# Neighbourhood attention: the score products of two heads alternate strip by strip

**Profile.** How to read it: one execution, slowest core, us unless ns; L and a number is a source line. 1 busy time by engine, 2 the same in 40 slices (tenths; PEclk the granted TensorE clock), 3 DMA queues, 4 the chain that set the end, 5 groups by cost and what they waited for, 6 DMA issues and landing times.

```text
span 2063.5 us, 20578 instructions
## 1 busy us (share of the span) xinstructions
PE 1934.4 (94%) x8184; PEld 972.2 (47%) x8184; DVE 739.8 (36%) x1579; ACT 386.6 (19%) x770; POOL 268.6 (13%) x366
## 2 busy tenths in 40 slices
PE   8999999999999999999996999999798999979896
PEld 4688844445565445446553434343243434334333
DVE  2356676634997566225344102020010202010013
ACT  1033332215663112013210110101001110100012
POOL 3433200004876000002100000000000000000000
PEclk9999999999999999999997999999999999999998
DMA  9033421211121424111505999999999999999995
GB/s 274 14 82 82 138 87 41 91 51 41 62 62 45 153 102 158 47 41 42 203 1 231 417 428 428 427 428 427 427 428 427 427 427 428 426 429 425 427 427 211
DMA packets 100941, 490.79 MB, mean 238 GB/s; under 512 B 5615, under 2 KB 49994, under 8 KB 76784
## 3 DMA queue, kind: packets, MB, share of 16 engines
q1 hardware_dynamic: 97376, 480.79, 57.9%
q0 software_dynamic: 3184, 8.58, 1.3%
q10 hardware_dynamic: 288, 0.11, 0.0%
HBM read 487.33 MB, written 2.38 MB: 237 GB/s over the span
## 4 chain that ended last, share of the span: by engine, by line
PE 65%; DMA 12%; DVE 6%; ACT 2%; issue 1%; POOL 0%; ACTq 0%; POOLq 0%; DVEq 0%
PE bank L1505 14%; DMA arena<-in_w_up 12%; PE bank L973 11%; PE bank L943 11%; PE bank L1536 10%; PE bank L1456 3%; PE bank L1374 3%; PE bank L1482 2%; PE bank L1526 2%; PE bank L1260 1%; PE bank L951 1%; PE bank L1329 1%; DVE arena L2367 1%; DVE arena L2368 1%; PE bank L933 1%
## 5 line engine op out<-in xcount | busy, mean ns | idle before, releaser
L1505 PE MATMUL bank<-arena 128*64 128x512 f32 x2048 | 468.4, 616 | 67.1 <-DMA arena<-in_w_up 67.1
L1505 PEld LDWEIGHTS bank<-arena 128*64 128x64 f32 x2048 | 160.5, 142 | 372.1 <-issue 372.0
L943 PE MATMUL bank<-arena 128*128 128x512 f32 x672 | 292.9, 593 | 0.0
L973 PE MATMUL bank<-arena 128*128 128x512 f32 x560 | 243.4, 593 | 0.6 <-ACT arena L1686 0.6
L1536 PE MATMUL bank<-arena 128*64 128x512 f32 x960 | 218.7, 615 | 0.0
L943 PEld LDWEIGHTS bank<-arena 128*128 128x128 f32 x672 | 126.0, 190 | 153.2 <-issue 153.2
L2716 DVE TENSOR_TENSOR arena<-arena,bank 128x512 f32<-128x512 f32 x64 | 42.1, 685 | 408.5 <-PE bank L1482 407.9
L2731 DVE TENSOR_TENSOR arena<-bank,arena 64x512 f32<-64x512 f32 x64 | 44.5, 695 | 364.1 <-ACT arena L1834 362.5
L973 PEld LDWEIGHTS bank<-arena 128*128 128x128 f32 x560 | 105.3, 190 | 129.6 <-issue 128.2
L1589 ACT ACTIVATE arena<-bank 128x512 f32<-128x512 f32 (+3 forms) x126 | 68.1, 544 | 402.9 <-PE bank L943 123.1
L1834 ACT ACTIVATE arena<-bank 64x512 f32<-64x512 f32 x64 | 37.6, 588 | 551.1 <-PE bank L1505 509.1
(11 more groups left out here) (316 smaller groups left out, 1918.9 us busy)
## 6 DMA issues: line engine op xcount, KB each, us to landing
arena<-in_w_gate SPq DMA_DIRECT2D x64, 2048.0 KB, 23.8
arena<-in_w_up SPq DMA_DIRECT2D x64, 2048.0 KB, 28.3
arena<-in_w_down SPq DMA_DIRECT2D x60, 2048.0 KB, 22.6
arena<-in_att_w_in SPq DMA_DIRECT2D x24, 512.0 KB, 7.3
arena<-in_rec_w_in SPq DMA_DIRECT2D x12, 1024.0 KB, 5.7
arena<-in_ple_w_gate SPq DMA_DIRECT2D x4, 2048.0 KB, 12.4
arena<-in_w_down SPq DMA_DIRECT2D x8, 1024.0 KB, 15.4
arena<-in_w_in SPq DMA_DIRECT2D x6, 1024.0 KB, 8.1
```

The source lines that it names most:

```text
L943: mm = pe.matmul(bank[:, :], w[:, k, c:c + P], xT[:, k, :], start=(k == 0), stop=(k == KT - 1))
L973: mm = pe.matmul(bank[:, :], x[:, k, :], w[:, k, :], start=(k == 0), stop=(k == 3))
L1505: mm = pe.matmul(banks[f][64 * part:64 * part + 64, :], xe[:, k, CAP * (e % 2):CAP * (e % 2) + CAP], w[:, kk, 512 * f:512 * f + 512], star ...
```

**Old kernel.**

| what | value |
|---|---|
| median of the runs | 2066.78 us |
| the profiled execution's own time | 2065.32 us |
| its span | 2063.5 us |
| TensorE matmul busy | 1934.4 us (94%) |
| VectorE, ScalarE busy | 739.8 us (36%), 386.6 us (19%) |
| mean granted TensorE clock | 0.974 |
| idle time of TensorE in the expert stage before L1505, until the transfer of in_w_up | 67.1 us |
| stretch of the neighbourhood scores (L1288), first to last start | 935.5 to 996.4 us |

**Task.**

```python
def neighbourhood_attention(q, k, v, rpb):
    ...
    def one_row(args):
        q_row, r = args
        rs = jnp.clip(r - kh // 2, 0, rows - kh)
        k_nb = lax.dynamic_slice_in_dim(kg, rs, kh, axis=1)[:, :, col_idx]
        v_nb = lax.dynamic_slice_in_dim(vg, rs, kh, axis=1)[:, :, col_idx]
        s = jnp.einsum('bchd,bicjhd->bhcij', q_row, k_nb).astype(F32)
        ...
        s = s + bias.astype(F32)[None]
        p = jax.nn.softmax(s.reshape(B, NA_HEADS, GRID_W, kh * NA_KW), axis=-1)
        p = p.reshape(s.shape).astype(v_nb.dtype)
        return jnp.einsum('bhcij,bicjhd->bchd', p, v_nb)
```

**Modification.** Within a pair and a bank's worth of strips, each strip of head 0 is now followed by the same strip of head 1, into another bank. The list of jobs gets the order head 0 bank 0, head 1 bank 0, head 0 bank 1, head 1 bank 1. VectorE reads the banks in that order for both heads in one function, waits first for the transposes of both heads of the pair before, and hands both heads' negated maxima to ScalarE at the end.

```diff
--- before.py
+++ after.py
@@ -281,8 +281,8 @@
     yield from tail(1, lambda i: [(("H", i), "act")], [(("fh3", i), "dve") for i in range(TT)])
 
     def scores(m):
-        for h in (2 * m, 2 * m + 1):
-            for b in range(2):
+        for b in range(2):
+            for h in (2 * m, 2 * m + 1):
                 yield ("s2", h, b), "dve"
 
     def out2(i, half):
@@ -1279,15 +1279,16 @@
             def pair_scores(m):
                 pe.wait_ge(*drained(("q2", m)))
                 pe.wait_ge(*drained(("k2", m)))
-                for n in range(2):
-                    r = slice(AD * n, AD * n + AD)
-                    for b in range(2):
-                        bank = job_bank(("s2", 2 * m + n, b))
-                        for at, strip in ((0, 2 * b), (strip_w[2 * b], 2 * b + 1)):
-                            w, key = strip_w[strip], strip_key[strip]
-                            mm = pe.matmul(bank[:, at:at + w], q2[m % 2][r, P * strip:P * strip + P],
+                for b in range(2):
+                    both = [job_bank(("s2", 2 * m + n, b)) for n in range(2)]
+                    for at, strip in ((0, 2 * b), (strip_w[2 * b], 2 * b + 1)):
+                        w, key = strip_w[strip], strip_key[strip]
+                        for n in range(2):
+                            r = slice(AD * n, AD * n + AD)
+                            mm = pe.matmul(both[n][:, at:at + w], q2[m % 2][r, P * strip:P * strip + P],
                                            k2[m % 2][r, key:key + w], start=True, stop=True)
-                        mm.then_inc(filled, 1)
+                            if strip % 2:
+                                mm.then_inc(filled, 1)
 
             def pair_transposes(m):
                 for n in range(2):
@@ -2558,26 +2559,29 @@
             def keys(m):
                 copy(k2[m % 2], ("k2", m))
 
-            def strip_scores(h):
-                n, o, bias = AH + h, 4 * (h % 2), bias2[h % 2]
-                if h >= 2:
-                    dve.wait_ge(filled, nth(("pt2", h - 2, 1)))
-                dve.wait_ge(bias_ready, 3 * h + 3)
-                for s in range(4):
-                    w = strip_w[s]
-                    dve.wait_ge(filled, nth(("s2", h, s // 2)))
-                    at = strip_w[s - 1] if s % 2 else 0
-                    ins = dve.tensor_tensor_reduce(cut(prob2[h % 2] + strip_at[s], w), led.bank(("s2", h, s // 2))[:, at:at + w],
-                                                   cut(bias + strip_bias[s], w), 1.0, NEG, ALU.add, ALU.max, mx[:, o + s:o + s + 1])
-                    if s % 2:
+            def strip_scores(m):
+                if m >= 1:
+                    dve.wait_ge(probs_in, 4 * AH + 8 * m)
+                    for n in range(2):
+                        dve.wait_ge(filled, nth(("pt2", 2 * m - 2 + n, 1)))
+                for b in range(2):
+                    for n in range(2):
+                        h = 2 * m + n
+                        dve.wait_ge(bias_ready, 3 * h + 3)
+                        dve.wait_ge(filled, nth(("s2", h, b)))
+                        for s in (2 * b, 2 * b + 1):
+                            w, at = strip_w[s], strip_w[s - 1] if s % 2 else 0
+                            ins = dve.tensor_tensor_reduce(cut(prob2[n] + strip_at[s], w), led.bank(("s2", h, b))[:, at:at + w],
+                                                           cut(bias2[n] + strip_bias[s], w), 1.0, NEG, ALU.add, ALU.max,
+                                                           mx[:, 4 * n + s:4 * n + s + 1])
                         ins.then_inc(by_dve, 1)
-                dve.wait_ge(*drained(("s2", h, 1)))
-                dve.wait_ge(probs_in, 4 * (n - 1))
-                dve.tensor_scalar(nmx[:, o:o + 4], mx[:, o:o + 4], -1.0, None, ALU.mult).then_inc(scores_in, 1)
+                dve.wait_ge(*drained(("s2", 2 * m + 1, 1)))
+                dve.wait_ge(probs_in, 4 * AH + 8 * m)
+                for n in range(2):
+                    dve.tensor_scalar(nmx[:, 4 * n:4 * n + 4], mx[:, 4 * n:4 * n + 4], -1.0, None, ALU.mult).then_inc(scores_in, 1)
 
             keys(0)
             strip_scores(0)
-            strip_scores(1)
             dve.wait_ge(*drained(("H", 3)))
             dve.wait_ge(*drained(("Z", 3)))
             zr, zi, hr, hi = fh[:, :, 0:256], fh[:, :, 256:512], hs[:, :, 0:256], hs[:, :, 256:512]
@@ -2616,8 +2620,7 @@
                     dve.tensor_copy(cut(pt2[n] + 768, 128)[0:64, :], led.bank(name)[0:64, 256:384])
                     dve.tensor_copy(cut(pt2[n] + 896, 128)[64:P, :], led.bank(name)[0:64, 384:512]).then_inc(by_dve, 1)
                 if m < NH // 2:
-                    strip_scores(2 * m)
-                    strip_scores(2 * m + 1)
+                    strip_scores(m)
                 dve.wait_ge(na_squared, m)
                 dve.tensor_scalar(token_order(mixT2[:, 1 + m, :]), strip_major(led.bank(("o2", m - 1))[:, :]),
                                   gain_mix[:, 1 + m:2 + m], None, ALU.mult).then_inc(by_dve, 1)
```

**Forecast.** The prediction took TensorE to bound the kernel where the change acts. A pair's scores would take some 0.35 us less than 2.58 us, four pairs giving 1.4 us, for a forecast of 2065.3 us, range 2063.3 to 2066.9.

**Outcome.** Change in run time: -0.18%.

| | before | after |
|---|---|---|
| median of 15 runs | 2066.49 us | 2062.09 us |
| lowest to highest | 2063.81 to 2067.76 us | 2060.01 to 2067.43 us |
| profiled execution, its span | 2065.32, 2063.5 us | 2063.79, 2062.0 us |
| TensorE matmul busy | 1934.4 us | 1930.4 us |

The ratio of the times is 0.9982, 95% interval 0.9974 to 0.9990: 3.7 us less (0.0018 times 2066.49), between 2.1 and 5.4. The medians in the table lie 4.4 us apart. The change made the kernel faster by a little under 0.2%.

A forecast was written before the change was run, and what follows sets the result against it.

The forecast's parts named there:

- The mechanism and its place: Pair scores on TensorE: 64 passes reordered, nothing added or removed, so neighbouring products on different partition halves run side by side.
- The size: Scores of four pairs: 0.35 us less a pair, 1.4 us in all; 2 us or a bit more with better overlap.
- what a pair gains: A pair's scores were to take 2.2 to 2.3 us instead of 2.58, some 0.35 us less.
- Its reading for the new order: Cost of a reordered score pass: 128 to 140 ns at 192 columns, 153 ns at 256, on average about 143.
- the stated range: Range of the forecast time of the whole kernel: 2063.3 to 2066.9 us.
- That the gain stays: Behind the scores: only 0.35 of 1.55 us of slack is used, ScalarE is not delayed, gain kept to the end.
- one premise wrong: Expert stage: the expert weights stream only after the router, so an earlier router moves their start.
- The way to the other side: TensorE's clock falls more often, or value products wait for VectorE: 2069 us; slower by over 0.2% had 0.04.
- The stretch of low clock that the prediction meant: One stretch of the expert stage where TensorE's clock is below full and might fall more often with shifted timing.
- the other half of that rival: Ahead of the value products: VectorE's longer joint chain makes them wait; 2069 us, slower by over 0.2% had 0.04.
- The chances: Whole kernel: faster by over 0.2% 0.05, within 0.2% 0.91, slower by over 0.2% 0.04.

**Why the prediction was wrong, and where it was right.**

**The main cause.** A score product of 64 dimensions uses half of TensorE's rows. Products on different halves overlap, products on the same half do not. With both heads forced onto one half the scores of a pair took 3.22 us, in the old order and in the new; with the heads on two halves they took 2.58 us when the half changed once, 1.82 us when it changed three times and 1.72 us when it changed with every product. The change goes from the second figure to the last, 0.86 us in each of four pairs, 3.4 us in all; the router's transposes start 3.41 us earlier in one trace and 3.70 in another, and the time fell by 3.7 us (2.1 to 5.4). The order of banks and of jobs and VectorE's joint order make no gain by themselves: with all of them kept and both heads on one half the scores took 3.22 us. Each change of the half was also a change of the bank, and whether the halves would overlap while writing one bank was not tested.

The Trainium skill, page "TensorE: Matmul & The Clock Gate", section "The mechanism" of its Part 3, says that a weight load overlaps with running matmuls only when its row group differs. The trace does not bear out that "only": with both heads on one half the weight loads of a pair took 187 ns each, and sixteen passes with their loads took 3.22 us, 201 ns a pass, of which the columns alone make 190 (224 on average at 0.85 ns). So the loads ran under passes of the same half. It is the passes themselves that run side by side: the 3584 columns of a pair would take 3.0 us one after the other at the 0.85 ns a column of the query and key projections (L943, 13.93 us for 32 passes of 512 columns over all 128 rows), and after the change the whole block takes 1.72. The Trainium skill, page "TensorEngine Tiling (Array Packing)", section "Theoretical Speedup", gives up to 2x for a contraction of 64 or less; here the two heads on one half against the two heads alternating is 3.22/1.72, or 1.87 times.

**The mechanism and its place: right.** The prediction said that the reordered products of the two halves would run side by side, that TensorE bounds this stretch, and that nothing is added. The traces show it: the value products start right behind the scores in both, at 956.40 and 954.54 us.

**The size: the step that failed.** The term that was wrong is what a pair gains, 0.35 us in the prediction and 0.86 us in the traces; four times that made 1.4 us where it was 3.4. The prediction took the cost of a pass from rows of the first attention, grouped by shape, divided their busy time by the count (128, 153 and 203 ns), settled on 143 ns, and set that against 161 ns, which was 2.58 us of the chain over 16. These are two different measures. A row by shape counts all time in which any matmul of its shape is in flight, and where shapes overlap the same microsecond stands in several rows. Groups by line and shape, TensorE, 925 to 1010 us, kernel before (busy us, mean ns):

```profile
L1288 PE MATMUL bank<-arena 64*128 64x192 f32 x32 | 7.9, 349 | 0.0
L1288 PE MATMUL bank<-arena 64*128 64x256 f32 x32 | 7.6, 376 | 0.0
```

and the kernel after:

```profile
L1288 PE MATMUL bank<-arena 64*128 64x192 f32 x32 | 4.4, 349 | 0.0
L1288 PE MATMUL bank<-arena 64*128 64x256 f32 x32 | 4.1, 376 | 0.0
```

Before, the two rows sum to 15.5 us, though the four blocks take 10.3 us in the chain; after, 8.5 us against 6.9. In the prediction's own measure a pass thus cost 247 ns (192 columns) and 238 ns (256) before and 138 and 128 after. Its reading for the new order was near for 192 columns (128 to 140) and 25 ns too high for 256 (153); the larger error is that it was compared with a number of another kind. In the measure of the blocks a pass cost 161 ns before and 1.72/16 = 108 ns after. The right row was a whole block of the first attention's scores, from its start to the start of what follows. The timeline of the kernel before, TensorE, 130 to 160 us (a row carries the shape of its first pass, but its sixteen passes have all four widths):

```profile
152.99 2.43 PE L1108 MATMUL bank<-arena 64*128 64x128 f32 x16
155.35 2.38 PE L1126 MATMUL bank<-arena 128*64 128x512 f32 x16
```

That block takes 2.36 us (155.35 less 152.99) for two heads, two passes and 128 + 256 + 384 + 512 columns, 5120 in all. The strips here have 3584 (2 heads, 2 passes, 896), so a block should take 2.36 x 3584/5120 = 1.65 us, an estimate that is 0.07 us below what was measured; it would have given 3.7 us and a time of 2063.1, inside the stated range but 1.0 us above the measured median. The 0.07 us are mostly a part that a block pays once and that must not be scaled. With both heads on one half 3584 columns follow each other in 3.22 us; alternating, each half has 1792 and the block takes 1.72. That is 0.84 ns a column and 0.22 us that are left over in both. An estimate by these two numbers gives the first attention's block, 2560 columns a half, 2.36 us, which is what it took. The prediction gave 1.4 us, and its range allowed 3.5 us less than the 2066.78 us it started from; a measured median of 2062.09 lies outside.

**That the gain stays: right, with one premise wrong.** The prediction counted 1.55 us of slack between VectorE's last copy and the value products and 0.35 us of use. The use was 0.86, and 0.70 us are left (954.54 less 953.84). ScalarE's exponentials still start 2.43 us behind the value products, so the joint handing over of maxima costs nothing. The prediction also said that the expert weights stream only after the router, whose earlier end would then start them earlier. They do not wait for it: four transfers are issued from 992.8 to 1019.7 us, and the issues go on 23 us ahead of the router's transposes at 1109.80, when SyncE is released by TensorE's products before the router (L1374). Timeline of SyncE, 1060 to 1125 us, before and then after:

```profile
1086.52 0.33 SPq L721 DMA_DIRECT2D arena<-in_w_gate  x1
```

```profile
1082.93 0.33 SPq L721 DMA_DIRECT2D arena<-in_w_gate  x1
```

Those products end earlier too, so the issue moves by 3.59 us and the gain is kept all the same.

**The way to the other side: its sign was there in one execution, its size was not.** The prediction put a time of 2069 us on a clock that is below full a little more often in the expert stage. In one profile of the change the first block of that stage had a granted clock of 0.55 instead of 0.70, and from the router's transposes to the end it took 955.6 us instead of 953.7. In another profile of the same kernel it was 0.72 and 953.6 us, so this came and went without any edit. The stretch of low clock that the prediction meant was read from the wrong slice of the page: it lies from 1083 to 1135 us, around the router, where the granted clock was 0.77, and from 1290 to 1341 us it was 0.97. TensorE waiting for VectorE ahead of the value products, the other half of that rival, shows nowhere but in the last pair, which has no scores in front: 1.8 us both before and after.

**The chances.** Within 0.2% had 0.91, and the ratio of 0.9982 is inside that bound by a hair; its interval reaches past it, and the two medians alone, 4.4 us apart, make 0.21%. With the price read from the block, 3.7 us, faster by over 0.2% (4.1 us) would have deserved about a third by my estimate, not 0.05.

**What to carry to other kernels.**

Where products contract over 64 partitions or fewer and there are two sets of them on different halves, interleave them: on the same half 16 passes cost 3.22 us, alternating 1.72, and changing sides after every two products already gives 1.82. All three were measured with a bank of its own for each half. Price such a change from a block that already has the overlap, from its first start to the start of what follows, and compare it with a block measured in the same way. Scale by columns only what is left of the block when the 0.2 us that it pays once are taken off; never divide a row grouped by shape by its count when the shapes overlap. Then look at whose slack the shorter block eats: here 1.55 us of slack became 0.70, and a second gain of that size would begin to wait.

**What the runs showed that I had not expected.**

- One change of the half hides more than one pass. Against 3.22 us, one change saves 0.64 us, three save 1.40 (0.47 each) and seven save 1.50; a pass on one half costs 0.20 us. The starts of the single passes in the trace show why. In the kernel before, the sixteen passes of a pair form two evenly spaced series of eight, the second head's beginning at 954.63 us together with the first head's fifth pass, so three passes of the first head were still to start. With the sides changed after every two products, which is four passes, the second series began 0.01 us behind the first. In both the first pass of the other half started as soon as the pass four places ahead of it in the program had. The trace does not name the half of a pass; the series are told apart by their spacing. No kernel put this to the test with longer blocks.
- A product that uses half of the rows saves no time by that alone, and costs none. Within a block on one half the passes start 0.16 us apart at 192 columns and 0.22 us apart at 256, which is the 0.85 ns a column of the projections over all rows. The 3.22 us of the block are 0.90 ns a column only because they contain the 0.2 us that a block pays once: its first pass is followed 0.10 us later than the others, and 0.09 us pass between its last and the value products.
